# Attention row maximum: one reduction over 1280 scores in place of two parts and their combination

## The diff under test

Each step's row maximum is one reduction over all 1280 columns, after the last score piece, and writes the negated maximum directly. The early partial maximum over the first 512 columns, the second over 768, their combination, the buffer between them and three semaphores go. The joint step has one reduction over four blocks of 256 in place of two over two blocks, and its exponentials wait for that one.

```diff
--- before.py
+++ after.py
@@ -1051,7 +1051,7 @@
             probs = [s.sb(f"probs{i}", [P, TOK]) for i in range(2)]
             NCOL = npairs * (2 * FULL + 4 * JOINT)
             negmax, rsum = s.sb("negmax", [P, NCOL]), s.sb("rsum", [P, NCOL])
-            part_max, rinv = s.sb("part_max", [P, 2 * FULL * npairs, 2]), s.sb("rinv", [P, NCOL])
+            rinv = s.sb("rinv", [P, NCOL])
             joint_hi, joint_lo = ([x[:, :1024].rearrange("p (h k q) -> p h k q", h=2, k=2) for x in two]
                                   for two in ((early.lo[:, 2, :], mkh[0]), (early.lo[:, 3, :], mkl[0])))
             joint_osb = product[:, :512]
@@ -1063,7 +1063,6 @@
             O = psum_banks(s, "values", 2)
             head_in = [s.sem(f"head_in{i}") for i in range(2)]
             mv_first, mv_in, gv_in, ks_in, x_in = s.sem("mv_first"), s.sem("mv_in"), s.sem("gv_in"), s.sem("ks_in"), s.sem("x_in")
-            s_first, part_done, rest_done = s.sem("s_first"), s.sem("part_done"), s.sem("rest_done")
             s_done, max_done, exp_done = s.sem("s_done"), s.sem("max_done"), s.sem("exp_done")
             t_done, hi_done, lo_done = s.sem("t_done"), s.sem("hi_done"), s.sem("lo_done")
             pv_done, osb_done, fold_done, o_done = s.sem("pv_done"), s.sem("osb_done"), s.sem("fold_done"), s.sem("o_done")
@@ -1200,8 +1199,6 @@
                             for x, (q, k) in enumerate(terms(h0 + i)):
                                 mm = nc.tensor.matmul(S[n % 2][:, c0:c0 + CTX], q[:, b * P:(b + 1) * P], k[:, :CTX],
                                                       start=(x == 0), stop=(x == len(terms(h0 + i)) - 1))
-                        if i == 0:
-                            mm.then_inc(s_first, 1)
                     mm.then_inc(s_done, 1)
 
                 def scores(n):
@@ -1230,8 +1227,6 @@
                         for x, (q, k) in enumerate(terms(h)):
                             mm = nc.tensor.matmul(S[n % 2][:, c0:c0 + w], q[:, b * P:(b + 1) * P], k[:, c0:c0 + w],
                                                   start=(x == 0), stop=(x == len(terms(h)) - 1))
-                        if p == 0:
-                            mm.then_inc(s_first, 1)
                     mm.then_inc(s_done, 1)
 
                 def joint_transposes(n):
@@ -1365,10 +1360,8 @@
             def _(act):
                 def exp(n):
                     if is_joint(n):
-                        act.wait_ge(part_done, n + 1)
+                        act.wait_ge(max_done, n + 1)
                         for i in range(4):
-                            if i == 2:
-                                act.wait_ge(max_done, n + 1)
                             c = column[n] + i
                             e = nc.scalar.activation(probs[n % 2][:, i * CTX:(i + 1) * CTX], S[n % 2][:, i * CTX:(i + 1) * CTX], ACT.Exp,
                                                      bias=negmax[:, c:c + 1], accum_out=rsum[:, c:c + 1])
@@ -1424,26 +1417,11 @@
 
             @block.vector
             def _(dve):
-                def first_part(n):
-                    dve.wait_ge(s_first, n + 1)
-                    if is_joint(n):
-                        c = column[n]
-                        nc.vector.tensor_reduce(negmax[:, c:c + 2], S[n % 2][:, :512].rearrange("p (b k) -> p b k", b=2), AX.X, ALU.max,
-                                                negate=True).then_inc(part_done, 1)
-                        return
-                    nc.vector.tensor_reduce(part_max[:, whole[n], 0:1], S[n % 2][:, :512], AX.X, ALU.max).then_inc(part_done, 1)
-
                 def maximum(n):
                     dve.wait_ge(s_done, n + 1)
-                    c = column[n]
-                    if is_joint(n):
-                        nc.vector.tensor_reduce(negmax[:, c + 2:c + 4], S[n % 2][:, 512:1024].rearrange("p (b k) -> p b k", b=2), AX.X, ALU.max,
-                                                negate=True).then_inc(max_done, 1)
-                        return
-                    nc.vector.tensor_reduce(part_max[:, whole[n], 1:2], S[n % 2][:, 512:TOK], AX.X, ALU.max).then_inc(rest_done, 1)
-                    dve.wait_ge(part_done, n + 1)
-                    dve.wait_ge(rest_done, whole[n] + 1)
-                    nc.vector.tensor_reduce(negmax[:, c:c + 1], part_max[:, whole[n], :], AX.X, ALU.max, negate=True).then_inc(max_done, 1)
+                    c, e = column[n], column[n + 1]
+                    scored = S[n % 2][:, :4 * CTX].rearrange("p (b k) -> p b k", b=4) if is_joint(n) else S[n % 2][:, :TOK]
+                    nc.vector.tensor_reduce(negmax[:, c:e], scored, AX.X, ALU.max, negate=True).then_inc(max_done, 1)
 
                 def inverse(n):
                     dve.wait_ge(exp_done, n + 1)
@@ -1505,22 +1483,17 @@
                     nc.vector.tensor_tensor(o_tok[:, b:b + 2, hd * HD:(hd + 1) * HD],
                                             O[G % 2][:, 256:256 + 2 * HD].rearrange("p (j e) -> p j e", e=HD),
                                             rinv[:, c:c + 2].unsqueeze(2).to_broadcast([P, 2, HD]), ALU.mult).then_inc(o_done, 1)
-                first_part(0)
                 maximum(0)
                 ret.finish(dve, ret.turns - 2)
                 low(0)
-                first_part(1)
                 maximum(1)
                 ret.finish(dve, ret.turns - 1)
                 nc.vector.tensor_tensor(fold[:, :], ident[:, :HD], ident[:, HD:], ALU.add).then_inc(folder, 1)
-                first_part(2)
                 for n in range(1, N + FLUSH0 + NP):
                     if n + 1 < N:
                         maximum(n + 1)
                     if n < N:
                         low(n)
-                    if n + 2 < N:
-                        first_part(n + 2)
                     if n - 3 in turn_of:
                         normalise(n - 3)
 
```

## The computation

```python
D_MODEL, SEQ, CTX_LEN, DEPTH = 1024, 1024, 256, 2
MLA_HEADS, MLA_NOPE, MLA_ROPE = 4, 64, 32      # 96 wide queries and keys
GQA_HEADS, GQA_KV_HEADS, GQA_DIM = 6, 2, 64
...
def attend(q, k, v):
    ...
    scale = d ** -0.5
    qb = jnp.moveaxis(q.reshape(b, hk, g, nb, Q_BLOCK, d), 3, 0)   # Q_BLOCK = 128
    def block(qi):
        s = jnp.einsum('bkgqd,bksd->bkgqs', qi, k).astype(F32) * scale
        p = jax.nn.softmax(s, axis=-1).astype(v.dtype)
        return jnp.einsum('bkgqs,bkse->bkgqe', p, v)
...
# latent queries read context and latent keys, 1280 in all;
# context queries (layer 0 only) read the 256 context keys
o_mla = attend(mq_x, jnp.concatenate([mk_c, mk_x], axis=2), jnp.concatenate([mv_c, mv_x], axis=2))
o_gqa = attend(gq_x, jnp.concatenate([gk_c, gk_x], axis=2), jnp.concatenate([gv_c, gv_x], axis=2))
```

## Where the time went without the edit

| | |
|---|---|
| time, median of 3 runs | 3343.19 us (3342.7 to 3344.98) |
| profiled execution: time, span | 3342.3 us, 3340.4 us |
| busy over the span: TensorE, VectorE, ScalarE | 98%, 67%, 37% |
| layer 0 attention, 444 to 760 us: TensorE, VectorE, ScalarE busy | 312.74, 271.48, 228.12 of 316 us |
| grouped heads of layer 1, 2290 to 2500 us: the same | 209.41, 188.73, 157.34 of 210 us |
| granted TensorE clock, both stretches | 1.00 |

### Its profile

One profiled execution on the slowest core, in us unless ns is written; L12 is line 12 of the kernel. 1 busy time (PEld: TensorE's weight loads), 2 busy tenths in 40 slices (PEclk: granted clock), 3 DMA queues, 4 the chain that ended last, 5 costly groups with the idle time before them and its releaser, 6 DMA issues. The chain is left out here.

```text
span 3340.4 us, 49280 instructions
## 1 busy us (share of the span) xinstructions
PE 3284.1 (98%) x18340; PEld 2785.6 (83%) x18340; DVE 2244.8 (67%) x3372; ACT 1246.4 (37%) x2073; POOL 1050.9 (31%) x1085
## 2 busy tenths in 40 slices
PE   8999999999999999999999999999999999999998
PEld 4888789998888888888887788789998788888886
DVE  6575678985378888888757453588982665656666
ACT  4332366774332222222224432466772322222222
POOL 0222210112344444444434122300104334343443
PEclk9999999999999999999999999999999999999999
DMA  6455472222112222222111334371212111111111
GB/s 253 152 190 197 149 213 52 70 63 78 33 64 78 79 77 79 76 79 77 38 38 77 125 138 148 111 212 34 75 42 81 38 50 50 44 50 44 57 44 57
DMA packets 99441, 301.83 MB, mean 90 GB/s; under 512 B 12384, under 2 KB 39136, under 8 KB 96992
## 3 DMA queue, kind: packets, MB, share of 16 engines
q1 hardware_dynamic: 99296, 299.86, 26.9%
HBM read 236.63 MB, written 63.18 MB: 90 GB/s over the span
## 5 line engine op out<-in xcount | busy, mean ns | idle before, releaser
L131 POOL TENSOR_TENSOR wlo<-raw,whi 128x256 fp32r<-128x256 f32 x516 | 496.4, 995 | 810.5 <-ACT whi L119 810.5
L2360 DVE SCALAR_TENSOR_TENSOR xT<-down_acc,mod,xT 128x512 f32<-128x512 f32 (+1 forms) x800 | 496.3, 693 | 235.8 <-PE down_acc L194 233.8
L2083 POOL TENSOR_TENSOR hid_lo<-y,hid_hi 128x256 fp32r<-128x256 f32 (+1 forms) x189 | 185.5, 1014 | 622.3 <-ACT hid_hi L2257 622.3
L2246 ACT ACTIVATE up<-up_acc 128x512 f32<-128x512 f32 (+1 forms) x210 | 115.5, 552 | 580.0 <-PE up_acc L194 579.0
L192 PE MATMUL up_acc<-mix_hi,whi 128*128 128x512 f32 (+1 forms) x875 | 323.4, 370 | 1.8 <-DVE mix_lo L487 0.9
L193 PE MATMUL up_acc<-mix_lo,whi 128*128 128x512 f32 (+1 forms) x875 | 322.4, 368 | 0.0
L194 PE MATMUL up_acc<-mix_hi,wlo 128*128 128x512 f32 (+1 forms) x875 | 321.8, 368 | 0.0
L192 PE MATMUL up_acc<-late_hi,whi 128*128 128x512 f32 (+1 forms) x860 | 316.5, 368 | 0.0
L193 PE MATMUL up_acc<-late_lo,whi 128*128 128x512 f32 (+1 forms) x860 | 316.3, 368 | 0.0
L194 PE MATMUL up_acc<-late_hi,wlo 128*128 128x512 f32 (+1 forms) x860 | 316.3, 368 | 0.0
L192 PE MATMUL down_acc<-hid_hi,first_whi 128*128 128x512 f32 (+1 forms) x825 | 304.5, 369 | 1.4 <-DVE xT L2407 1.4
(11 more groups left out here) (367 smaller groups left out, 7436.4 us busy)
## 6 DMA issues: line engine op xcount, KB each, us to landing
raw<-in_w_rest SPq DMA_DIRECT2D x112, 512.0 KB, 3.3
norm_buf<-in_w_ada SPq DMA_DIRECT2D x78, 512.0 KB, 4.3
first_raw<-in_w_rest SPq DMA_DIRECT2D x57, 512.0 KB, 3.3
proj_scratch<-stage SPq DMA_DIRECT2D x18, 640.0 KB, 5.2
raw<-in_w_first SPq DMA_DIRECT2D x21, 512.0 KB, 6.7
ada_raw<-in_w_ada SPq DMA_DIRECT2D x6, 1536.0 KB, 14.2
xT<-proj_scratch SPq DMA_DIRECT2D x4, 1920.0 KB, 9.4
xT<-in_xT SPq DMA_DIRECT2D x8, 640.0 KB, 24.9
```

Of the source, the lines that this page charges most:

```text
L131: m = nc.gpsimd.tensor_tensor(self.lo[k][:, x:x + 256], self.raw[k][:, x:x + 256], self.hi[k][:, x:x + 256].bitcast(f32), ALU.subtract)
L2083: m = nc.gpsimd.tensor_tensor(hid_lo[:, x:z], y[1][:, x:z], hid_hi[:, x:z].bitcast(f32), ALU.subtract)
L2246: nc.scalar.activation(up[half][:, pc:pc + w], ub[c][:, :w], ACT.Copy).then_inc(up_evac, 1)
L2360: nc.vector.scalar_tensor_tensor(xs, db[g % DB][:, :w], mod_of(layer, 5, m, c), xs, ALU.mult, ALU.add).then_inc(added, 1)
```

## Expected

The prediction took the attention loop between TensorE and VectorE, from last score to subtraction to next scores, as the bound. Stalls of 10.6 us (grouped) and 2.6 us (latent), 13 us together, led to 3356 us, range 3345 to 3366.

## Measured

The edit hardly moved the run time (+0.32%).

The kernel with one reduction per row took 3353.94 us (median of 9 runs, 3351.74 to 3355.75) against 3343.09 us before (9 runs), a ratio of 1.0032 with a 95% interval of 1.0023 to 1.0041: 10.9 us slower.

A forecast was written before the change was run, and what follows sets the result against it.

The forecast's parts named there:

- That less VectorE work would not help: Attention loop: instructions leave VectorE, but the stretch from last score to first subtraction counts; 0.75 chance of slower.
- The rival in the prediction: Grouped steps: VectorE's sheer work limits; shedding 0.3 us returns waits, about 10 us in all, 3333 us; chance of faster 0.10.
- The cost of the long reduction, 1.49 us from 512 and 768 columns: Row maximum on VectorE: 1.04 ns a column plus 0.16 us, so 1280 columns take 1.49 us.
- That the subtraction would come 0.2 to 0.3 us later: VectorE after the last score: stretch to the subtraction goes from 1.13 to about 1.45 us, less some 0.1.
- That turns with a fold have room: Attention steps with a fold: they have room for the later subtraction; no cost was counted for them.
- The sum, 48 grouped turns x 0.22 plus 32 latent x 0.08 = 13 us: Steps without a fold, eight in each of ten head pairs: TensorE stalls add 10.6 + 2.6 = 13 us.
- the grouped term: Grouped heads' steps without a fold: 48 at 0.22 us each, 10.6 us in all.
- The latent term: Latent heads' steps without a fold, with longer scores: 32 at 0.08 us each, 2.6 us in all.

## Looking back

### Why the prediction was right

**The main cause.** VectorE's row reduction lies in a loop, one turn of it for each step (one head and 128 queries): TensorE finishes a step's scores, VectorE reduces them to their maximum, VectorE then subtracts the high part of the step before's probabilities, and that frees the PSUM buffer for TensorE's next scores. Before, the stretch behind the last score held a reduction of 768 columns and a combination; the first 512 columns had been reduced while TensorE still wrote the others. One reduction of 1280 columns put all of it behind the last score, and the subtraction started 1.73 us after the start of the last score matmul in place of 1.55 (grouped-query heads) or 1.46 (latent heads). Grouped turns of the loop with no fold (the adding up of two output halves on TensorE) grew from 3.57 to 3.75 us, latent ones from 4.03 to 4.19. Summed over the turns that is 10.2 us, against 10.9 us measured (3343.09 to 3353.94): 5.2 from grouped turns, 1.1 from those that also transpose finished outputs (a flush), 3.8 from latent turns, 0.5 from the first turn of each layer, less 0.4 in all others. With that one reduction cut to 1024 columns, the queries scaled by a constant and nothing else moved, the kernel took 3338.4 us: the length of the reduction is the cause, not the missing instructions or semaphores.

**That less VectorE work would not help: right.** VectorE was busy 49 us less and the kernel 10.9 us slower. Putting 159 early reductions of 0.69 us back, unused, cost only 4 us, and that through the start of the row reduction (0.10 us later in grouped turns). The rival in the prediction, that VectorE's sheer work limits the grouped steps and the kernel gets to 3333 us, is wrong. The Trainium skill, "VectorE: DVE Perf Modes", section "Rules for kernel authors", advises to keep the number of operations low in chained VectorE work; here the kernel with 325 fewer was the slower one, and the measurement decides. What counted was how much of the reduction stood behind the last score.

**The cost of the long reduction, 1.49 us from 512 and 768 columns: right.** It took 1.491 us, and 1024 columns 1.225; from 512 to 768 columns (0.691 to 0.957 us) a column had cost 1.04 ns. The Trainium skill, "VectorE: DVE Perf Modes", section "Rules for kernel authors", says to expect 1× of a reduction, the page's mode of one result a cycle; a fixed cost for each column, as in these rows, agrees.

**That the subtraction would come 0.2 to 0.3 us later: nearly right.** It was 0.18 us for grouped heads, just under that, where the normalisation (VectorE's scaling of an earlier step's output) used to delay the reduction's start by 0.1 us and no longer does, and 0.27 us for latent heads.

**That turns with a fold have room: right.** They took 3.88 us after 3.89 (grouped) and 4.47 both times (latent). A spare reduction put into the fold turns alone of the kernel before gave 3341.9 us, no slower than the 3343.0 beside it, but moved the subtraction by 0.07 us only; in the other turns it moved it by 0.13 us and gave 3347.2. The firmer evidence is that the change itself put the subtraction of the fold turns 0.21 us later (1.52 to 1.73) and they took no longer.

**The sum, 48 grouped turns x 0.22 plus 32 latent x 0.08 = 13 us: two terms mis-sized, in opposite directions.** By the turns, the grouped term came to 6.3 us, not 10.6: 33 turns at 0.16, 12 with a flush at 0.09, which have about 0.1 us of room while TensorE transposes the outputs, and three beside the joint step (the context queries of both heads) at nothing. The latent term came to 3.8 us, not 2.6: their room was about 0.1 us of a delay of 0.27, so 26 turns lost 0.15 each on average; of the 32 that the prediction counted, five with a flush lost nothing. The start of each layer's attention, not counted, added 0.5. That 13 us came so near the measured 10.9 is in part luck, as the two errors had opposite signs.

**Not part of it.** In the profiled execution of the changed kernel the granted clock fell to its lower level at the start of layer 1's attention and two turns took 2.95 us longer; the span outside attention was 2.0 us shorter. A kernel with the old reductions showed the same fall, and one with the long reduction did not. What makes the fall come in one execution and stay away in another was not tried. The difference doesn't rest on such falls: among timed runs with the same mean granted clock, the changed kernel took 3353.8 us and the kernel before 3343.4 at 0.996 (means of 3 and 6 runs), 3354.5 and 3343.9 at 0.995 (5 and 5), 10.4 and 10.6 us apart.

### What to carry to other kernels

Splitting a reduction paid here because its first part ran while the producer was still writing: what counts is the work behind the last piece, not the number of instructions or an engine's busy time. Follow the loop through the buffer that is written again, and count the turns in which the producer has nothing else to do; only there does a delay cost its full length. A total of waits can hide such a delay, because pushed instructions don't show up as idle time; compare the lengths of whole turns.

### What was not expected

A reduction of 64 columns that took 0.21 us delayed the instruction behind it by 0.13 us only, since that one started before the reduction had ended (2414.54 against 2414.62 us in the trace): a dose of delay has to be read from the start of what comes next, not from the duration of what was put in.

TensorE's waits for the subtraction rose by 1.3 us in the stretch from 2280 to 2500 us (5.3 to 6.6; 6.9 in the stretch moved along with the turns), though layer 1's 18 grouped turns without flush or fold, nearly all of them in that stretch, took 3.2 us longer. Latent turns grew by 0.16 us with no such wait in the rows at all.
